# Seven block products instead of eight for pairs of gate and up tiles in three feed-forward blocks

**Profile.** One profiled execution on the slowest core, in us unless ns is written; L12 is line 12 of the kernel. 1 busy time (PEld: TensorE's weight loads), 2 busy tenths in 40 slices (PEclk: granted clock), 3 DMA queues, 4 the chain that ended last, 5 costly groups with the idle time before them and its releaser, 6 DMA issues.

```text
span 2157.4 us, 30419 instructions
## 1 busy us (share of the span) xinstructions
PE 1914.9 (89%) x11687; PEld 1397.2 (65%) x11687; DVE 1319.1 (61%) x2197; ACT 809.2 (38%) x1285; POOL 606.8 (28%) x650
## 2 busy tenths in 40 slices
PE   6999778787776776778999999999999999989999
PEld 3997754343222222225888888888887788778887
DVE  4877696576666666645544858455456654586544
ACT  3336232222111111112444565344435444475443
POOL 1000267666666666665000001323000000011000
PEclk9999999999999989999999999999999999999999
DMA  9973499999999999997855421035555555415653
GB/s 357 361 266 98 163 351 381 362 364 369 367 376 361 374 362 360 383 376 265 251 187 186 133 80 41 5 117 178 189 181 175 177 193 188 162 59 176 191 182 115
DMA packets 251470, 510.35 MB, mean 237 GB/s; under 512 B 14810, under 2 KB 165036, under 8 KB 248284
## 3 DMA queue, kind: packets, MB, share of 16 engines
q0 software_dynamic: 74416, 270.83, 33.2%
q1 hardware_dynamic: 173802, 233.95, 33.0%
q10 hardware_dynamic: 3138, 4.00, 0.6%
HBM read 507.68 MB, written 1.05 MB: 236 GB/s over the span
## 4 chain that ended last, share of the span: by engine, by line
PE 59%; POOL 11%; DVE 10%; DMA 7%; issue 6%; another core or an unknown queue 4%; ACT 3%; SPq 0%; ACTq 0%; DVEq 0%; POOLq 0%
PE bank_pair L760 22%; PE bank_pair L794 11%; PE bank_pair L443 9%; POOL big L1978 7%; PE bank_pair L1850 4%; DMA big<-in_peer_v,aux 3%; POOL hf L1978 2%; DVE big L2096 2%; PE bank_pair L3225 2%; POOL aux L1978 1%; PE bank_pair L2720 1%; DMA big<-in_peer_u,aux 1%; DVE w_lo L354 1%; PE bank_pair L809 1%
## 5 line engine op out<-in xcount | busy, mean ns | idle before, releaser
L354 DVE TENSOR_TENSOR w_lo<-w_raw,w_hi 128x2048 fp32r<-128x2048 f32 x196 | 449.2, 2293 | 257.7 <-ACT w_hi L349 257.4
L349 ACT ACTIVATE w_hi<-w_raw 128x2048 fp32r<-128x2048 f32 x196 | 374.6, 1912 | 219.5 <-PE bank_pair L760 107.4
L1850 PE MATMUL bank_pair<-big 128*128 128x512 f32 x676 | 346.9, 642 | 114.1 <-DMA big<-in_peer_v,aux 80.5
L1850 PEld LDWEIGHTS bank_pair<-big 128*128 128x128 f32 x676 | 122.6, 199 | 314.7 <-DMA big<-in_peer_v,aux 179.5
L2096 DVE SCALAR_TENSOR_TENSOR big<-big,bank_pair 128x1024 f32<-128x1024 f32 x172 | 209.1, 1218 | 121.3 <-DMA big<-in_peer_u,aux 108.5
L760 PE MATMUL bank_pair<-w_hi,hh 128*128 128x512 f32 x704 | 277.5, 396 | 3.1 <-DVE x L1654 1.7
L760 PE MATMUL bank_pair<-w_lo,hh 128*128 128x512 f32 x704 | 273.1, 390 | 0.0
L760 PE MATMUL bank_pair<-w_hi,hl 128*128 128x512 f32 x704 | 265.6, 390 | 0.2 <-DVE hl L695 0.2
L1978 POOL DMA_INDIRECT big<-in_peer_v,aux x172 | 164.6, 957 | 108.4 <-issue 50.4
L1978 POOL DMA_INDIRECT big<-in_peer_u,aux x172 | 168.0, 977 | 72.6 <-issue 47.8
L1963 ACT ACTIVATE big<-ident,aux 128x128 f32<-128x128 f32 x252 | 84.0, 390 | 234.6 <-issue 99.5
(11 more groups left out here) (516 smaller groups left out, 3275.8 us busy)
## 6 DMA issues: line engine op xcount, KB each, us to landing
w_raw<-in_ffn_w_in SPq DMA_DIRECT2D x176, 512.0 KB, 4.7
w_raw<-in_ffn_w_out SPq DMA_DIRECT2D x44, 1024.0 KB, 4.9
big<-in_w_mod SPq DMA_DIRECT2D x24, 1024.0 KB, 8.1
w_raw<-in_w_in SPq DMA_DIRECT2D x22, 1024.0 KB, 9.6
w_raw<-in_rwkv_w_rkv SPq DMA_DIRECT2D x12, 1024.0 KB, 5.7
w_raw<-in_peer_w_query SPq DMA_DIRECT2D x8, 1024.0 KB, 5.7
w_raw<-in_w_kv SPq DMA_DIRECT2D x8, 1024.0 KB, 5.1
w_raw<-in_w_out SPq DMA_DIRECT2D x4, 1024.0 KB, 5.1
```

The costliest lines, as they stand in the source:

```text
L349: act.activation(to, w_raw[i][:, :], ACT.Copy).then_inc(S("w_hi"), 1)
L354: dve.tensor_tensor(lo, w_raw[i][:, :], hi.bitcast(F32), ALU.subtract).then_inc(S("w_lo"), 1)
L1850: mm = pe.matmul(bank[4 + 2 * tt + half][:, :], diag[:, r % VDIAGS, :], ring_rows[turn % RROWS][:, half * 512:(half + 1) * 512], start=(r ...
```

**Timings so far.**

| | before |
|---|---|
| profiled execution / span | 2159.34 us / 2157.4 us |
| TensorE busy (granted clock) | 1914.9 us, 89% (0.973) |
| VectorE busy | 1319.1 us, 61% |
| ScalarE busy | 809.2 us, 38% |
| GpSimd busy | 606.8 us, 28% |
| DMA | 510.35 MB, mean 237 GB/s |
| chain that ended last | PE 59%, POOL 11%, DVE 10%, DMA 7% |
| chain, feed-forward products | L760 22%, L794 11% |

**Computes.**

```python
def swiglu(h, w_in, w_out):
    gate, up = jnp.split(h @ w_in, 2, axis=-1)
    return (jax.nn.silu(gate) * up) @ w_out
...
x = x + 0.5 * swiglu(rms_norm(x, ffn_norm[l, 0]), ffn_w_in[l, 0], ffn_w_out[l, 0])
```

**Modification.** In blocks 0, 1 and 3 the tiles 2+3, 5+6 and 8+9 are taken as pairs. For a pair, gate (512 columns) and up (512 columns), two token halves and two feature halves form a 2 x 2 by 2 x 2 block product, which is computed by seven block products (Strassen and Winograd's scheme) in place of eight; each has 12 products of 512 columns. Write b11, b21 for the gate weights over the two feature halves and b12, b22 for the up weights. Four sums of token blocks are made once per block. Of the four weight sums, t1 = b12 + b11 and t3 = b12 + b22 (the signs lie in the token sums) are made by a load and a second, accumulating transfer from GpSimd's queue; t2 = t1 + b22 and t4 = t2 + b21 by VectorE. All seven operands are then split like slots. Five partial sums on VectorE and one copy on ScalarE join the results. Block 2 keeps its loop; the others are written out, and their last tile's order is new: in block 3 the residual's transposes move. The diff, cut to its core:

```diff
+WIDE_FFNS = (0, 1, 3)
...
+FFN_UNITS = {f: [("R", i) for i in range(FTILES)] if f not in WIDE_FFNS else
+             [("R", 0), ("R", 1), ("S", 2), ("R", 4), ("S", 5), ("R", 7), ("S", 8), ("R", 10)] for f in range(4)}
+def ffn_slots(f):
+    units, slots = FFN_UNITS[f], []
+    for at, (kind, tile) in enumerate(units):
+        before = [("o", t) for t in range(units[at - 1][1] if at else 0, tile)]
+        if kind == "R":
+            slots += [("g0", tile), ("g1", tile)] + before
+        else:
+            slots += [(step, tile) for step in ("b11", "t1", "t2")] + before +                 [(step, tile) for step in ("t3", "b21", "t4", "b22")]
+    return slots + [("o", FTILES - 1)]
+FFN_SLOTS = {f: ffn_slots(f) for f in range(4)}
+FFN_COUNT = {f: len(FFN_SLOTS[f]) for f in range(4)}
...
+        wide_silu, wide_up = ([big[:, 6 * SLOTW + (2 * i + tt) * 512:6 * SLOTW + (2 * i + tt + 1) * 512] for tt in range(TT)]
+                              for i in range(2))
+        wide_raw = {"b11": bigs(0), "t2": bigs(0), "t4": bigs(0), "t3": bigs(1), "b21": bigs(2), "b22": bigs(3),
+                    "t1": hf[:, :, :].rearrange("p k t -> p (k t)")}
+        WIDE_HOME = {"t1": 0, "b11": 1, "t3": 2, "b22": 3, "b21": 4}
+        WIDE_SOURCE = {"t1": (0, 1), "b11": (0, 0), "t3": (0, 1), "b22": (1, 1), "b21": (1, 0)}
+        WIDE_ADDED = {"t1": (0, 0), "t3": (1, 1)}
+        WIDE_SUMS = {"t2": 1, "t4": 2}
+        token_flat = bigs(7)
+        token_sum = bigs(5).rearrange("p (s k t) -> p s k t", s=4, k=4)
+        token_hi, token_lo = (over_big[i][:, :].rearrange("p (s k t) -> p s k t", s=4, k=4) for i in (4, 7))
+        wide_act_hi, wide_act_lo = over_big[5][:, 0:1024], over_big[5][:, 1024:2048]
...
+        def wide_block(f, tile, half, g):
+            w_in = A["ffn_w_in_2"][f // 2, f % 2].rearrange("(k p) c -> p k c", p=P)
+            return w_in[:, 4 * half:4 * half + 4, tile * CW + g * FF:(tile + 2) * CW + g * FF]
+        def wide_pool(pool, f):
+            for kind, tile in FFN_UNITS[f]:
+                if kind == "S":
+                    for step in ("t1", "t3"):
+                        wide_landed(pool, step, f, tile)
+                        pool.dma_start(wide_raw[step].rearrange("p (k c) -> p k c", k=4),
+                                       wide_block(f, tile, *WIDE_ADDED[step]), accum_op=ALU.add)                            .then_inc(S(f"{step}_added"), 16)
...
+                def wide(block, i):
+                    if i == 2:
+                        sp.wait_ge(S("slot_done"), base + 2)
+                    else:
+                        sp.wait_ge(S("w_lo"), SLOT[f, "t4" if block == "b11" else block, i - 3] + 1)
+                        if block == "t1":
+                            wide_summed(sp, "t2", f, i - 3)
+                    sp.dma_start(wide_raw[block].rearrange("p (k c) -> p k c", k=4), wide_block(f, i, *WIDE_SOURCE[block]))                      .then_inc(S(f"wide_loaded{WIDE_HOME[block]}"), 16)
+                ring("g0", 1)
+                ring("g1", 1)
+                ring("o", 0)
+                wide("t1", 2)
+                wide("b11", 2)
+                wide("b22", 2)
+                wide("t3", 2)
+                wide("b21", 2)
+                for i in (2, 5, 8):
+                    ring("o", i - 1)
+                    ring("g0", i + 2)
+                    ring("g1", i + 2)
+                    ring("o", i)
+                    if i < 8:
+                        wide("t1", i + 3)
+                        wide("t3", i + 3)
+                        wide("b21", i + 3)
+                        wide("b11", i + 3)
+                        wide("b22", i + 3)
+                        ring("o", i + 1)
+                ring("o", FTILES - 2)
+                ring("o", FTILES - 1)
+                return
...
+            def block(tile, step, b, a_hi, a_lo, start, stop):
+                n = SLOT[f, step, tile]
+                pe.wait_ge(S("w_lo"), n + 1)
+                wh, wl = (w[n % WRING][:, :].rearrange("p (k c) -> p k c", k=4) for w in (w_hi, w_lo))
+                for k in range(4):
+                    for m, (a, w) in enumerate(((a_hi, wh), (a_hi, wl), (a_lo, wh))):
+                        mm = pe.matmul(bank[b][:, :], a[:, k, :], w[:, k, :], start=(start and k == 0 and m == 0),
+                                       stop=(stop and k == 3 and m == 2), skip_group_check=True)
+                mm.then_inc(S("slot_done"), 1)
...
+            def of_tokens(tt, half):
+                return [a[:, 4 * half:4 * half + 4, tt * P:(tt + 1) * P] for a in (hh, hl)]
+            def of_sums(i):
+                return token_hi[:, i, :, :], token_lo[:, i, :, :]
+            def wide_products(tile):
+                w = wide_number(f, tile)
+                def summed(count):
+                    pe.wait_ge(S("ffn_sum"), EARLIER["ffn_sum"] + 5 * w + count)
+                block(tile, "b11", 0, *of_tokens(0, 0), True, False)
+                pe.wait_ge(S("token_sum"), EARLIER["token_sum"] + WIDE_FFNS.index(f) + 1)
+                block(tile, "t1", 3, *of_sums(0), True, False)
+                block(tile, "t2", 1, *of_sums(1), True, False)
+                n = SLOT[f, "o", tile - 1]
+                down_wait(n, tile - 1)
+                for part in range(4):
+                    mm = down(n, n % WRING, False, False, part)
+                mm.then_inc(S("slot_done"), 1)
+                summed(1)
+                block(tile, "t3", 1, *of_sums(2), False, False)
+                pe.wait_ge(S("gate_copy"), EARLIER["gate_copy"] + w + 1)
+                block(tile, "b21", 0, *of_tokens(0, 1), False, True)
+                summed(2)
+                block(tile, "t4", 1, *of_tokens(1, 1), False, True)
+                summed(3)
+                block(tile, "b22", 3, *of_sums(3), False, True)
...
+            def ordinary_products(tile):
+                n = SLOT[f, "g0", tile]
+                gate_up(n, 0, n % WRING, (0, 2))
+                wide_turn(tile - 2)
+                gate_up(n + 1, 1, (n + 1) % WRING, (0, 2))
+                wide_down(tile - 2)
+                wide_down(tile - 1)
+                turn_act(tile, 2)
...
+            last_n = base + FFN_COUNT[f] - 1
+            if f in WIDE_FFNS:
+                for tile in (2, 5, 8):
+                    wide_products(tile)
+                    if tile < 8:
+                        ordinary_products(tile + 2)
+                n = SLOT[f, "g0", FTILES - 1]
+                gate_up(n, 0, n % WRING, (0, 2))
+                wide_turn(8)
+                gate_up(n + 1, 1, (n + 1) % WRING, (0, 2))
+                wide_down(8)
+                n += 1
+                down_wait(n + 2, FTILES - 2)
+                if f == 3:
+                    turn_residual(0)
+                    turn_residual(1)
...
+                act.wait_ge(S("token_sum_hi"), EARLIER["token_sum_hi"] + 2 * WIDE_FFNS.index(f) + 1)
+                act.activation(over_big[4][:, :], bigs(5), ACT.Copy).then_inc(S("token_sum_hi"), 1)
             act_round(0, 0)
...
+                    gate_copy(tile)
+                    hi.upto(at + 7)
+                    wide_silu_out(tile, 0)
+                    hi.upto(at + 9)
+                    wide_silu_out(tile, 1)
+                    hi.upto(at + 10)
+                    wide_round(tile)
+                    hi.upto(at + 11)
+                    silu(tile + 2, SLOT[f, "g0", tile + 2], (0, 2))
...
+            def token_copy():
+                o(dve.tensor_tensor(token_flat, hh[:, :, :].rearrange("p k t -> p (k t)").bitcast(F32),
+                                    hl[:, :, :].rearrange("p k t -> p (k t)").bitcast(F32), ALU.add))
+            def token_sums():
+                o.wait()
+                a11, a21, a12, a22 = (fm(token_flat)[:, 4 * half:4 * half + 4, tt * P:(tt + 1) * P]
+                                      for half in range(2) for tt in range(TT))
+                first, second, third, fourth = (token_sum[:, i, :, :] for i in range(4))
+                o(dve.tensor_tensor(first, a21, a22, ALU.subtract))
+                o(dve.tensor_tensor(third, a11, a21, ALU.subtract))
+                o.wait()
+                o(dve.tensor_tensor(second, first, a11, ALU.subtract))
+                o.wait()
+                o(dve.tensor_tensor(fourth, a12, second, ALU.add))
+                o.wait()
+                dve.sem_inc(S("token_sum_hi"), 1)
+            def token_rest():
+                dve.wait_ge(S("token_sum_hi"), EARLIER["token_sum_hi"] + 2 * WIDE_FFNS.index(f) + 2)
+                dve.tensor_tensor(over_big[7][:, :], bigs(5), over_big[4][:, :].bitcast(F32), ALU.subtract)\
+                   .then_inc(S("token_sum"), 1)
+            def wide_sum(step, tile):
+                if step == "t2":
+                    wide_added(dve, "t1", f, tile)
+                    wide_landed(dve, "b22", f, tile)
+                    dve.wait_ge(S("w_lo"), SLOT[f, "b11", tile] + 1)
```

(170 more changed lines are left out.)

90 lines of the change are left out of this document (68 added, 22 removed).

**Forecast.** TensorE was taken to set the time in the feed-forward blocks. The terms -24.6 + 4 + 21 + 1.5 + 1 gave +3 us; with each wait rounded up, the forecast was set at 2158 us, range 2143 to 2173.

**Outcome.** The edit cost 2.9% of the run time.

The changed kernel takes 2225.58 us (median of nine runs, 2216.66 to 2230.48): 1.0293 times the kernel before, 95% interval 1.0272 to 1.0314, so some 63 us slower. The ratio compares runs on the same chip and is used throughout; the plain medians lie 66 us apart. The profiled execution took 2221.19 us, its span is 2219.5 us.

The account below looks back on a forecast made before the run.

Parts of the forecast that it names:

- The products saved: Feed-forward pairs on TensorE: 84 products in place of 96, 2.7 us less a pair, 24.6 us over nine pairs.
- The work of VectorE and ScalarE at later pairs: Later pairs: each operand is ready 0.1 to 0.8 us before it is wanted; 4 us allowed for all pairs.
- VectorE at the openings: Openings of changed blocks: added copy and sums on VectorE make TensorE wait 7 us each, 21 us over three blocks.
- 1 us at the end of the last block: End of the last changed block: 1 us added.
- the four forecast kinds: Opening waits: first transpose 2 us, first down product 2.4 us, second transpose 1.2 us, block t1 1.3 us.
- The transfers: Second block: GpSimd is busy until 1479.2, so its first accumulating transfer starts late, 1.5 us more.
- The strongest way to slower: Openings: accumulating transfers land 6 us later than assumed, VectorE waits behind them, about 2176 us; slower in all 0.23.

**Why the prediction was wrong.**

The forecast was 2158 us, no change; measured were 2225.58 us, 2.9% more. The main cause of the loss is weights that land late behind a burst of transfers: in short stretches the changed blocks ask for more transfer time than the 16 DMA engines have, and the load that is needed first stands in its queue behind five that are needed later. With every transfer of a pair cut to a quarter, and all instructions and waits kept, the kernel took 2167.19 us, so the transfers cost some 55 of the 63 us. With six of the late loads issued into another queue, and every byte still moved, it took 2186.77 us, some 41 us less than the changed kernel. Over the three changed blocks as wholes the DMA share is only 0.64 to 0.70, so it is the burst and its order that cost, not the total.

- **The products saved: 2.7 us a pair, 24.6 us in all. Right.** With the transfers cut, three tiles with a pair take 47.78 us on TensorE in place of 50.43: 2.65 us less.

- **The work of VectorE and ScalarE at later pairs: 4 us allowed for nine pairs. Right, even generous.** With the transfers cut, nothing but TensorE is on the chain there. Seven more operations on VectorE per pair and three more splits fit between the products.

- **VectorE at the openings, 21 us of waits, and 1 us at the end of the last block. Right in kind; the waits were smaller, and other terms were missed.** In the second block's opening of the changed kernel the first transposes wait 2.3 us (2 were forecast) and the first down product 2.5 us (2.4). With the transfers cut, the waits of the four forecast kinds at the three openings are 14.5 us in all. Yet that kernel is 7.8 us slower than the kernel before, so 24.6 + 7.8 = 32.4 us stand against the saving. Missed were a wait of 2.8 us at the end of the first two blocks, where the last tile's rounding on VectorE now stands behind the split of the last down slot, and 8.0 us of products that ran slowly. Some 4 us are not located. With the token sums left out as well, 12.5 us more went.

- **The transfers: 1.5 us for one late start on GpSimd. This is the step that failed.** The prediction walked through every split and sum, as if each weight had landed, and never added up DMA time. A pair has five plain loads and two accumulating ones of 1 MB, in place of four plain ones. While the late loads are under way the DMA share is 1.08, that is, full. The load that suffers most is none of the seven: it is the down projection's slot of the pair's second tile, issued in SyncE's queue behind the five loads for the next pair. It landed 16 to 19 us after its issue (5.0 us is the median of all the down loads), ScalarE stood in order before its split with the next pair's splits behind it, and TensorE waited six times, 25.5 us in all and up to 5.5 us at a time, and ran slowly after the longer waits. Issued by ScalarE into a queue of its own, it was used after 11 us, and the whole kernel took 2186.77 us: six loads moved, some 41 us gained, nothing computed differently. That is the larger part of the loss. The late start on GpSimd by itself shows no cost: with the transfers cut, TensorE waits 1.1 us for t1's split in each of the three openings, the second with its late start among them.

- **The strongest way to slower, 2176 us: accumulating transfers that land late at the openings. True, but the smaller part.** With the first pair's transfers alone cut to a quarter the kernel took 2207.94 us, 13 us less by the ratios. In the second block it was t1's accumulating transfer that ended last (13.1 us); in the first and the last it was t3: its plain load landed 24.7 and 18.5 us after its issue, and only then could its accumulating transfer start, which took 11.9 and 11.8 us more.

- **Accumulating as such is not the cause.** Without the 18 accumulating transfers the kernel took 2170.19 us; with them whole and the plain loads cut to a quarter, 2172.50 us. Either brings the DMA work under what the engines can do in the time: while the first block's late load is under way the share is 0.74 and 0.82 in place of 1.08, and the load is split 8.8 and 9.6 us after its issue in place of 16.5.

- **The slow products are a consequence of the waits.** After the 4.8 us wait for t1's split, the products of the second block run 0.43 us apart in place of 0.23, at half the granted clock, the 1.2 GHz level. The windows of the changed kernel, first that stretch, then two later ones (span, busy of PE, PEld, DVE, ACT, POOL, clock, DMA share, GB/s):

```profile
1525.00:1531.00 6.00, 5.67 (x13) 4.51 (x14) 5.19 (x4) 2.33 (x3) 0.00 (x0) 0.50 0.00 1
1537.00:1545.00 8.00, 8.00 (x37) 6.64 (x36) 6.59 (x5) 3.97 (x3) 2.12 (x2) 1.00 1.05 389
1545.00:1555.00 10.00, 10.00 (x45) 8.07 (x44) 9.89 (x9) 6.82 (x5) 0.44 (x1) 1.00 1.10 262
```

Here 13 products begin in 6 us at 0.50, where 37 begin in 8 us at 1.00. Not every wait did this: after the 2.2 us wait for the second block's first late load the clock stayed at 1.00 and the 24 down products took 5.76 us, after the 5.5 us wait for its second one they took 7.34 us in place of 5.44. In the three blocks slow products make about 28 us of the loss, beside 57 us more of idle time, less 24.6 us of products. The Trainium skill, in "TensorE: Matmul & The Clock Gate", section "What's actually happening", says that an idle TensorE falls to half rate and comes back only after it has been busy; the trace agrees, with 0.50 granted after that wait and 1.00 by 1537 us.

On the queues: the Trainium skill, in "DMA: Bandwidth & Descriptors", section "Issuing engines are not separate DMA queues", says that transfers started by different engines run on the same 16 DMA engines and interleave, and that starting them from several only saves the issue time. Read as a rule on the kernel's time, it says that the moved load should have gained nothing; the measurement differs: the load that the next step needs was used 5.5 us earlier, and the kernel gained some 41 us. The same page's section "Queues, rings and completion order" says that each engine takes packets from its queues in turn, and the earlier landing agrees with that.

The sum, in parts of the 63 us: 24.6 saved; 32.4 lost with the transfers cut (20.0 us of waits on VectorE at the openings and the ends, 8.0 us of slower products, some 4 us not located; 12.5 of the 32.4 go with the token sums); 13 lost to the openings' transfers; 41 to the down load. That makes 62 us. The 12.5, 13 and 41 are differences of two ratios, uncertain by some 6 to 12 us each, so that the sum agrees within that and no closer.

**What to carry to other kernels.**

When a change saves products by moving more weights, add up DMA time per stretch as one adds up an engine's time, and count an accumulating transfer for what it costs. Walk through every load in the order of its queue, also those that the change does not touch: the one that is needed soonest may stand behind a burst that is needed last, and a second queue for it is cheap. Where TensorE has no gap, a longer wait also costs slow products behind it, so a saving of 2.7 us is gone with a single late load.

**What the runs showed of the hardware.**

An accumulating transfer from GpSimd's queue costs here about twice the DMA time of a plain load from SyncE's. The two large queues of the kernel without accumulations (packets, MB, share of 16 engines in a span of 2165.5 us):

```profile
q0 software_dynamic: 74416, 270.83, 33.0%
q1 hardware_dynamic: 159546, 243.38, 32.9%
```

Those of the kernel with all transfers of pairs cut to a quarter (span 2164.7 us):

```profile
q0 software_dynamic: 77008, 275.55, 34.5%
q1 hardware_dynamic: 142266, 207.99, 28.8%
```

In the changed kernel 18.87 MB of accumulating traffic (289.70 less 270.83) take 36.7% of 2219.5 us less 33.0% of 2165.5 us, which is 100 us or 5.3 us a MB (5.7 in the kernel with the plain loads alone cut, where the queue takes 37.9% of 2168.0 us). The 35.39 MB of plain loads that the quarters leave out take 32.9% of 2165.5 less 28.8% of 2164.7, 89 us or 2.5 us a MB. No run moves the same tiles without adding from GpSimd's queue, so the adding and the queue are not told apart. In the windows above the engines are as full (1.10) at 262 GB/s from 1545 to 1555 us, just after both accumulating transfers of a pair were issued (1541.45 and 1544.16 us), as at 389 GB/s (1.05) in the 8 us before 1545, mostly of plain loads.
